# A hybrid decoder step on one core: turned K/V pairs kept in token order for the compression matmuls

## The chip, the cores and the metric

The kernel runs on one core of a Trainium2 chip. The metric is the device time of one execution in microseconds (us). "Us" below are always of this kind; "ns" are nanoseconds. TensorE's matmuls are called PE, its weight loads PEld, VectorE is DVE, ScalarE is ACT, GpSimd is POOL, and SyncE's DMA queue is SPq.

## The reference, cut to what matters

The kernel computes one layer of a decoder for a prompt of 512 tokens and for 8 samples of one new token each, which have 1024 earlier tokens in a paged cache. One of the mixers is a sparse attention. It reads the keys and values of the earlier tokens also in compressed form: blocks of 32 tokens, one every 16 tokens, are each pressed to one key and one value by a small two-layer network.

```
def compress_blocks(rows, pe, w1, w2):          # rows (b, l, g = 2 heads, d = 64)
    chunks = rows.reshape(b, n_chunk, 16, g, d)
    blocks = jnp.concatenate([chunks[:, :-1], chunks[:, 1:]], axis=2)   # 32 tokens
    blocks = blocks + pe[None, None, :, None, :]
    flat = jnp.moveaxis(blocks, 3, 2).reshape(b, n_chunk - 1, g, 32 * d)
    return jax.nn.gelu(flat @ w1) @ w2          # w1 (2048, 128), w2 (128, 64)
```

For a sample there are 63 blocks for each of the two heads, for the prompt 31. All of it is in float32. The first product, `flat @ w1`, is the one that the change touches.

## The kernel before, in words

The kernel runs in five stages, each closed by a barrier of all engines (`close`): `project`, `stream`, `attend`, `mix` and `experts`. Only `stream` is touched. The other stages matter in so far as they come behind it.

`stream` goes over nine sequences in the order `ORDER` (samples 0 and 1, the prompt, samples 2 to 7). The cached rows of a sample come in as two halves of 512 tokens each (`load_half`, four buffers in `w_a`). GpSimd rearranges each half (`sort`, lines 741 and 744). TensorE turns it (`turn`, lines 844 to 856): a unit is four transposes of 128 columns into one PSUM bank, 4 or 5 by turns. Units 0 to 3 of a sequence are keys and values that are to be compressed, the rest are keys of the other branches and of the memory. The banks are emptied by turns by ScalarE (`out`, line 792) and VectorE (`out`, line 579). Units 0 to 3 go into the tile `XT`, the others into `KsT`, `KwT` and `KmT`.

`sort` puts two neighbouring tokens, of 64 channels each, on the 128 partitions, so a "column" of the turned bank is a pair of tokens. A sequence has 512 such pairs for each head. The first product needs for output block n the pairs 8n to 8n + 15, so tap l (of 16) reads the pairs l, l + 8, l + 16 and so on. Before the change, `XT` has for each of K/V, slot of three sequences and head the form [8, 64]: pair number 8m + r lies at [r, m]. The evictions write it that way, by reading the PSUM bank with a step of 8 elements.

`compress` (lines 869 to 886) runs once for every three sequences and for K and V each: 16 taps, each one matmul with the weights `w1[:, q, l, :]` (128 by 128, stationary) and 3 slots x 2 heads x 63 blocks = 378 columns of `XT` as the moving operand, summed in one bank. An f32 matmul shows as two records in the trace. The names of a record give the moving operand first and the stationary one behind it. Group 0 is computed after the third sequence was turned, group 1 after the sixth, and group 2 at the end. VectorE and ScalarE then do the gelu (`gelu`, lines 581 to 593, and `tanh`), and `blocks_k` and `blocks_v` (lines 910 to 921) do the second product.

The position terms `pe` come in through slot 2 of `XT`: GpSimd clears its second half (line 750) and copies 16 pairs of positions into it (line 753), ahead of the first group; a column of the product then holds the bias. The prompt fills only the first half of that slot.

Three lines in other stages turn a tile with every eighth element as the stationary operand: line 1455 (`mixed[0:r, t % 2, k:D:KD]`, KD = 8), line 1481 (the same of `hn`) and line 1925 (the same of `xg`). Line 431 is the first projection, line 1468 the output projection; their operands lie side by side. In `experts`, lines 1777 and 1781 load the expert weights into ten buffers, of which eight lie in `w_a`, `w_b` and `z`, which the stages before it use.

Of the kernel before, what the change touches and what calls it, by code (L numbers as in the profile page):

```python
# [17 lines left out]
BF16 = mybir.dt.bfloat16  # L18
# [6 lines left out]
P = 128  # L25
# [7 lines left out]
R, G = 4, 2  # L33
# [11 lines left out]
NC_S = PAST // 16 - 1  # L45
# [119 lines left out]
class Kernel:  # L165
# [313 lines left out]
    def stream(self):  # L479
# [4 lines left out]
        nc, I, O = self.nc, self.ins, self.outs  # L484
        st = ExitStack()
# [2 lines left out]
        kvc = self.xg.rearrange("p u (c a t d) -> p u c a t d", c=2, a=4, t=2)  # L488
        winK = self.sb("winK", [P, 2, 4, 128], stack=st)
        memK = self.sb("memK", [P, 2, 2, 256], stack=st)  # L490
        XT = self.sb("XT", [P, 2, 3, G, 8, 64], stack=st)
        KsT = self.sb("KsT", [P, 1024], stack=st)
        KwT = self.sb("KwT", [P, 512], stack=st)
        KmT = self.sb("KmT", [P, 2, 256], stack=st)
# [8 lines left out]
        Q = self.sb("Q", [P, NB * 72], stack=st)  # L503
        Qm = self.sb("Qm", [P, 2, NB * 36], stack=st)
        kTn = self.sb("kTn", [P, 2, NB], stack=st)
        zb = XT[0:1, 0, 0, 0, :, :].rearrange("p r m -> p (r m)")[:, 0:256].bitcast(BF16)
        gat = self.sb("gat", [NB, 24], stack=st)
        g64 = self.sb("g64", [64, 3], stack=st)

# [1 line left out]
        v_in, w_in_, zeroed, steps_d, vs_ready, xt_cleared, pe_ready = (S(n) for n in (  # L511
            "v_in", "cmp_w_in", "zeroed", "stream_dve", "vs_ready", "xt_cleared", "pe_ready"))
# [52 lines left out]
        def _(dve):  # L565
# [3 lines left out]
            def out(s):  # L569

                for u in range(1, units[s], 2):
                    dve.wait_ge(turned, first[s] + u + 1)
                    if u < 4:
                        dst = XT[:, u % 2, slot_of[s], :, :, 32 * (u // 2):32 * (u // 2) + 32]
                        src = ps[:, 5, :].rearrange("p (g m r) -> p g r m", g=G, r=8)
                    else:
                        dst = KsT[:, 512:1024] if u == 5 else KmT[:, :, :].rearrange("p a n -> p (a n)")
                        src = ps[:, 5, :]
                    nc.vector.tensor_copy(dst, src).then_inc(out_d, 1)
# [144 lines left out]
        @block.gpsimd  # L724
        def _(pool):
            nc.gpsimd.memset(zb, 0.0).then_inc(zeroed, 1)
            nc.gpsimd.memset(Q[:, :], 0.0).then_inc(zeroed, 1)
            nc.gpsimd.memset(Qm[:, :, :], 0.0).then_inc(zeroed, 1)
            nc.gpsimd.memset(w2pad[:, :, :], 0.0).then_inc(zeroed, 1)
            nc.gpsimd.memset(scb[:, :], 0.0).then_inc(zeroed, 1)  # L730
            nc.gpsimd.memset(imp[:, :, :], 0.0).then_inc(zeroed, 1)

            def sort(i):

                s, hf = HALVES[i]
                self.half_in(pool, i)
                if i >= 2:
                    r, h = HALVES[i - 2]
                    pool.wait_ge(turned, first[r] + 2 * h + 2)
                for c in range(2):  # L740
                    ins = nc.gpsimd.tensor_copy(kvc[:, i % 2, c, :, :, :], raw[:, i % 4, c, :, 0:256].rearrange("p t (a d) -> p a t d", a=4))
                ins.then_inc(sorted_, 1)
                if s < NB:
                    nc.gpsimd.tensor_copy(Vs[:, s, 2 * hf:2 * hf + 2, :, :].rearrange("p c t d -> p (c t) d"),
                                          raw[:, i % 4, :, :, 384:512].rearrange("p c t d -> p (c t) d")).then_inc(vs_ready, 1)

            sort(0)
            sort(1)

            nc.gpsimd.memset(XT[:, :, 2, :, :, 32:64].rearrange("p q g r m -> p q (g r) m"), 0.0).then_inc(xt_cleared, 1)  # L750
            pool.wait_ge(xt_cleared, 1)
            pool.wait_ge(self.w1_in, 32)
            nc.gpsimd.tensor_copy(XT[:, :, 2, 0, :, 32:34], self.pe_pos[:, :, :].rearrange("p q (a r) -> p q r a", r=8)).then_inc(pe_ready, 1)
            sort(2)

            pool.wait_ge(gsig, 1)
            pool.dma_start(self.gate_dram, gat[:, :]).then_inc(gate_out, 16)
            for i in range(3, 6):
                sort(i)
            pool.wait_ge(gate_out, 16)  # L760
            with nc.allow_non_contiguous_dma("192 gates"):
                for b in range(NB):
                    pool.dma_start(g64[H * b:H * b + H, :], self.gate_dram[b].rearrange("(q c) -> c q", q=3)).then_inc(gate_in, 16)
            for i in range(6, len(HALVES)):
                sort(i)
            pool.wait_ge(turned, NUNIT)
            nc.gpsimd.memset(zb2, 0.0).then_inc(zeroed, 1)

        @block.scalar
        def _(act):  # L770
            srcw = I["cache_win"].rearrange("(b p j) c -> b p j c", b=NB, j=4)
            srcm = I["cache_mem"].rearrange("(b p j) c -> b p j c", b=NB, j=2)

            def load(b):
                act.dma_start(winK[:, b % 2, :, :], srcw[b, :, :, 0:128]).then_inc(wk_in[b % 2], 16)
                act.dma_start(memK[:, b % 2, :, :], srcm[b, :, :, 0:256]).then_inc(mk_in[b % 2], 16)

            load(0)
            load(1)
            act.wait_ge(gclamp, 1)  # L780
            nc.scalar.activation(gat[:, :], gat[:, :], ACT.Exp, scale=-1.0).then_inc(gexp, 1)

            def out(s):

                for u in range(0, units[s], 2):
                    act.wait_ge(turned, first[s] + u + 1)
                    if u < 4:
                        dst = XT[:, u % 2, slot_of[s], :, :, 32 * (u // 2):32 * (u // 2) + 32]
                        src = ps[:, 4, :].rearrange("p (g m r) -> p g r m", g=G, r=8)
                    else:  # L790
                        dst, src = KsT[:, 0:512] if u == 4 else KwT[:, :], ps[:, 4, :]
                    nc.scalar.copy(dst, src).then_inc(out_a, 1)
                if s + 2 < NB:
                    act.wait_ge(turned, first[s] + 8)
                    load(s + 2)

            def tanh(j, q):
                act.wait_ge(hx_ready, 2 * j + q + 1)
                nc.scalar.activation(gt[:, q, :], gt[:, q, :], ACT.Tanh, scale=0.7978845608028654).then_inc(he_ready, 1)

            for s in ORDER[0:3]:
                out(s)
            for j in range(2):
                a, b, c = ORDER[3 * j + 3:3 * j + 6]
                tanh(j, 0)
                out(a)
                tanh(j, 1)
                out(b)
                out(c)
            tanh(2, 0)  # L810
            act.wait_ge(steps_d, marks["mmax"])
            nc.scalar.activation(smb[:, :], smb[:, :], ACT.Exp, bias=sst[0:32, 1, 1:2], scale=SCALE,
                                 accum_out=sst[0:32, 1, 2:3]).then_inc(es, 1)
            act.wait_ge(steps_d, marks["wmax"])
            nc.scalar.activation(swb[:, 1:513], swb[:, 1:513], ACT.Exp, bias=sst[:, 2, 1:2], scale=SCALE,
                                 accum_out=sst[:, 2, 2:3]).then_inc(es, 1)
            tanh(2, 1)

            act.wait_ge(steps_d, marks["cmax"])
            nc.scalar.activation(scb[:, 0:NC_S], scb[:, 0:NC_S], ACT.Exp, bias=sst[:, 0, 1:2], scale=SCALE,  # L820
                                 accum_out=sst[:, 0, 2:3]).then_inc(es, 1)
            act.wait_ge(steps_d, marks["smax"])
            nc.scalar.activation(ssb[:, 0:1025], ssb[:, 0:1025], ACT.Exp, bias=sst[:, 3, 1:2], scale=SCALE,
                                 accum_out=sst[:, 3, 2:3]).then_inc(es, 1)

        @block.tensor
        def _(pe):
# [41 lines left out]
            def compress(j, q, taps):  # L869

                if taps[0] == 0:
                    last = ORDER[3 * j + 2]
                    upto = first[last] + min(4, units[last])
                    pe.wait_ge(out_a, upto // 2)
                    pe.wait_ge(out_d, upto // 2)
                    if j == 0:
                        pe.wait_ge(self.w1_in, 32)
                        pe.wait_ge(pe_ready, 1)
                        pe.wait_ge(q_ready, 1)
                    else:  # L880
                        pe.wait_ge(kc_ready if q == 0 else vc_ready, j)
                for l in taps:
                    ins = nc.tensor.matmul(ps[:, 6 + q, 0:NG3], w1[:, q, l, :],  # L883
                                           XT[:, q, :, :, l % 8, l // 8:l // 8 + NC_S].rearrange("p s g m -> p (s g) m"), start=(l == 0), stop=(l == 15))
                if l == 15:
                    ins.then_inc(hid_in_psum, 1)

# [1269 lines left out]
```

## Time and profile before

| what | us |
|---|---|
| median of the three runs | 1154.26 |
| lowest and highest of them | 1147.13, 1156.38 |
| the profiled execution, its own time | 1156.38 |
| its span, from the first to the last instruction | 1154.6 |
| PE busy in the span | 947.3 (82%) |
| PEld busy | 561.5 |
| DVE, ACT, POOL busy | 345.7, 169.3, 108.4 |
| DMA, mean over the span | 237 GB/s |

The profiled execution is one of the three. Busy times of engines overlap, so they do not add up to the span. Matmuls are pipelined: a record lasts from its start to its modelled end, and the next may start before that. So the busy time of a group divided by its records is the distance from one to the next where they stand in a row, and is less than the length of one.

### The profile page before, as it was taken

The page shows a single profiled execution, that of the slowest core. Times are in us where ns is not written, and L with a number is a line of the kernel's source. Part 1 is how long each engine was busy: PE and PEld are TensorE (multiplying, and loading weights), DVE is VectorE, ACT ScalarE, POOL GpSimd, SP SyncE. Part 2 cuts the span into 40 slices and gives each one's busy share as a digit, 9 for nine tenths or more (in the row PEclk, how much of TensorE's full clock was granted, in tenths as well). Part 3 has the DMA queues.
Part 4 walks back from the last instruction along what each step waited for, and adds up shares of the span by engine and source line. Part 5 has one row for each costly group of instructions (what it writes and reads, how often), then busy time and mean ns, then how long its engine had stood idle before and what let it go on. Part 6 is the DMA issues. An engine that isn't in the chain of part 4 may idle for free. (4 is left out here: it accounts for less than half of the span.)

```text
span 1154.6 us, 14003 instructions
## 1 busy us (share of the span) xinstructions
PE 947.3 (82%) x5663; PEld 561.5 (49%) x5663; DVE 345.7 (30%) x788; ACT 169.3 (15%) x403; POOL 108.4 (9%) x128
## 2 busy tenths in 40 slices
PE   4899939999778999979996399988877777777775
PEld 2455415555457777665455255544434334343432
DVE  2322252313336557833534411101111011111110
ACT  1121121212104333420101000000000000000000
POOL 0000023211000000000000101111111111011111
PEclk9999969999977667988996599999999999999998
DMA  9662018568016000035216289999999999999992
GB/s 390 289 198 60 14 55 197 125 153 210 27 33 251 1 1 1 1 146 218 93 54 258 98 345 417 410 415 416 420 414 415 414 413 418 409 412 412 417 387 75
DMA packets 63977, 273.66 MB, mean 237 GB/s; under 512 B 10448, under 2 KB 26639, under 8 KB 38111
## 3 DMA queue, kind: packets, MB, share of 16 engines
q1 hardware_dynamic: 50135, 255.70, 56.7%
q0 software_dynamic: 7376, 12.85, 4.1%
q10 hardware_dynamic: 6400, 4.20, 1.7%
q8 instruction: 46, 0.75, 0.3%
q14 instruction: 20, 0.16, 0.0%
HBM read 266.16 MB, written 19.10 MB: 247 GB/s over the span
## 5 line engine op out<-in xcount | busy, mean ns | idle before, releaser
L1913 PE MATMUL ps<-w_a,xTe 128*64 128x256 f32 x640 | 78.4, 392 | 27.7 <-DMA w_a<-in_w_up 14.6
L1913 PE MATMUL ps<-w_b,xTe 128*64 128x256 f32 x640 | 76.7, 384 | 25.7 <-DMA w_b<-in_w_up 15.6
L431 PE MATMUL ps<-w_b,xT 128*128 128x454 f32 (+1 forms) x240 | 81.8, 552 | 0.7 <-ACT z L403 0.7
L1823 POOL DMA_INDIRECT out_y<-yb,halves x32 | 50.1, 1565 | 296.5 <-ACT yb L2035 293.1
L1913 PEld LDWEIGHTS ps<-w_a,xTe 128*64 128x64 f32 x640 | 45.6, 140 | 57.8 <-DMA w_a<-in_w_up 21.0
L1913 PEld LDWEIGHTS ps<-w_b,xTe 128*64 128x64 f32 x640 | 44.4, 136 | 55.0 <-DMA w_b<-in_w_up 22.9
L2035 ACT ACTIVATE yb<-ps,slot_w 128x512 f32<-128x512 f32 x32 | 22.0, 687 | 287.5 <-PE ps L1938 283.5
L1994 DVE SCALAR_TENSOR_TENSOR gc<-gc,ps 128x256 f32<-128x256 f32 x32 | 13.5, 421 | 162.9 <-ACT gc L2029 162.9
L883 PE MATMUL ps<-XT,w_a 128*128 128x378 f32 x192 | 62.0, 482 | 0.0
L1468 PE MATMUL ps<-w_b,xg 128*128 128x512 f32 x128 | 58.0, 613 | 1.9 <-ACT xg L1538 1.3
L1913 PE MATMUL ps<-z,xTe 128*64 128x256 f32 x384 | 45.8, 384 | 16.4 <-DMA z<-in_w_up 8.5
L1913 PE MATMUL ps<-more,xTe 128*64 128x256 f32 x384 | 45.9, 384 | 16.1 <-DMA more<-in_w_up 9.6
L431 PEld LDWEIGHTS ps<-w_b,xT 128*128 128x128 f32 (+1 forms) x240 | 38.2, 173 | 40.2 <-issue 40.2
L1996 DVE TENSOR_TENSOR hh<-gc,ps 128x256 f32<-128x256 f32 x32 | 13.5, 422 | 145.1 <-PE ps L1913 145.1
L1174 PEld LDWEIGHTS ps<-z,pT 128*128 128x128 f32 x320 | 43.3, 217 | 15.3 <-ACT pT L1314 13.1
L1174 PE MATMUL ps<-z,pT 128*128 128x64 f32 x320 | 46.4, 304 | 2.8 <-DVE pT L1280 2.6
L883 PEld LDWEIGHTS ps<-XT,w_a 128*128 128x128 f32 x192 | 36.1, 190 | 23.2
L2000 DVE COPY hTe<-ps 128x256 f32<-128x256 f32 x32 | 13.6, 425 | 106.3 <-PE ps L1897 106.3
L1913 PEld LDWEIGHTS ps<-z,xTe 128*64 128x64 f32 x384 | 26.9, 136 | 33.5 <-DMA z<-in_w_up 12.1
L1913 PEld LDWEIGHTS ps<-more,xTe 128*64 128x64 f32 x384 | 26.6, 136 | 33.6 <-DMA more<-in_w_up 14.1
L1785 POOL DMA_INDIRECT xg<-hn_dram,pairs x16 | 16.9, 1058 | 272.7 <-DVE pairs L1756 140.7
L2029 ACT ACTIVATE gc<-ps 128x256 f32<-128x256 f32 x32 | 12.3, 384 | 194.6 <-PE ps L1913 194.6
(365 smaller groups left out, 1330.5 us busy)
## 6 DMA issues: line engine op xcount, KB each, us to landing
w_a<-in_w_gate SPq DMA_DIRECT2D x20, 1024.0 KB, 28.0
w_a<-in_w_up SPq DMA_DIRECT2D x20, 1024.0 KB, 28.1
w_a<-in_w_down SPq DMA_DIRECT2D x20, 1024.0 KB, 28.6
w_b<-in_w_gate SPq DMA_DIRECT2D x20, 1024.0 KB, 28.0
w_b<-in_w_up SPq DMA_DIRECT2D x20, 1024.0 KB, 28.6
w_b<-in_w_down SPq DMA_DIRECT2D x20, 1024.0 KB, 27.9
w_a<-in_cache_kv SPq DMA_DIRECT2D x64, 256.0 KB, 5.8
z<-in_w_gate SPq DMA_DIRECT2D x12, 1024.0 KB, 27.8
```

The lines of the kernel that those rows point to most:

```text
L431: ins = nc.tensor.matmul(in_psum(t, a), xT[:, t % 2, k, 0:r], rhs, start=(k == 0), stop=(k == KD - 1))
L883: ins = nc.tensor.matmul(ps[:, 6 + q, 0:NG3], w1[:, q, l, :], XT[:, q, :, :, l % 8, l // 8:l // 8 + NC_S].rearrange("p s g m -> p (s g) m" ...
L1174: ins = nc.tensor.matmul(ps[:, 6, 64 * c:64 * c + 64], pT[:, j, at:at + 128], z[:, k, v:v + 64], **add)
L1468: ins = nc.tensor.matmul(ps[0:r, 4 + a, :], mT[:, k, 0:r], w_out[:, k, 512 * a:512 * a + 512], start=(k == 0), stop=(k == KD - 1))
L1785: pool.indirect_dma_start(out=self.xg[:, p % 2, :], out_offset=None, in_=self.hn_dram, in_offset=bass.IndirectOffsetOnAxis(ap=self.pairs[: ...
L1823: pool.indirect_dma_start(out=rows, out_offset=bass.IndirectOffsetOnAxis(ap=self.halves[:, n:n + 1].bitcast(U32), axis=0), in_=yb[:, slot, ...
L1913: ins = nc.tensor.matmul(ps[h * CAP:h * CAP + CAP, bank, 0:FH], xT[:, n // 2 % 2, k, CAP * slot:CAP * slot + CAP], w[:, k, h * FH:h * FH + ...
L1994: ch.then(nc.vector.scalar_tensor_tensor(gc[:, slot, :], gc[:, slot, :], 1.0, g, ALU.add, ALU.mult))
L1996: nc.vector.tensor_tensor(hh[:, slot, :], gc[:, slot, :], u, ALU.mult).then_inc(hh_ready, 1)
L2000: nc.vector.tensor_copy(hT[:, :, :].rearrange("p k s -> p (k s)"), ps[:, 5, 0:KF * CAP]).then_inc(hT_ready, 1)
L2029: nc.scalar.activation(gc[:, n % 2, :], ps[0:2 * CAP, n % 2, 0:FH], ACT.Tanh, scale=0.5).then_inc(ge_ready, 1)
L2035: nc.scalar.activation(yb[:, n % 2, :], ps[0:2 * CAP, 6 + n % 2, :], ACT.Copy, scale=self.slot_w[:, n:n + 1]).then_inc(y_copied, 1)
```

## The change

`XT` is kept in the order in which the turned pairs come: its last axes [8, 64] become one axis of 512, pair number as it is. The evictions of units 0 to 3 copy their bank without rearranging it. The clearing of the second half of slot 2 and the copy of the positions follow. The matmul of `compress` now takes for tap l the columns l, l + 8, up to l + 8 x 62 of each slot and head. The small tile of zeros `zb` lies in the same place in the new form. Nothing else changes.

```diff
@@ stream
-        XT = self.sb("XT", [P, 2, 3, G, 8, 64], stack=st)
+        XT = self.sb("XT", [P, 2, 3, G, 512], stack=st)
...
-        zb = XT[0:1, 0, 0, 0, :, :].rearrange("p r m -> p (r m)")[:, 0:256].bitcast(BF16)
+        zb = XT[0:1, 0, 0, 0, 0:256].bitcast(BF16)
@@ vector, out(s); the same on scalar with ps[:, 4, :]
-                        dst = XT[:, u % 2, slot_of[s], :, :, 32 * (u // 2):32 * (u // 2) + 32]
-                        src = ps[:, 5, :].rearrange("p (g m r) -> p g r m", g=G, r=8)
+                        dst = XT[:, u % 2, slot_of[s], :, 256 * (u // 2):256 * (u // 2) + 256]
+                        src = ps[:, 5, :].rearrange("p (g n) -> p g n", g=G)
@@ gpsimd
-            nc.gpsimd.memset(XT[:, :, 2, :, :, 32:64].rearrange("p q g r m -> p q (g r) m"), 0.0).then_inc(xt_cleared, 1)
+            nc.gpsimd.memset(XT[:, :, 2, :, 256:512], 0.0).then_inc(xt_cleared, 1)
...
-            nc.gpsimd.tensor_copy(XT[:, :, 2, 0, :, 32:34], self.pe_pos[:, :, :].rearrange("p q (a r) -> p q r a", r=8)).then_inc(pe_ready, 1)
+            nc.gpsimd.tensor_copy(XT[:, :, 2, 0, 256:272], self.pe_pos[:, :, :]).then_inc(pe_ready, 1)
@@ tensor, compress
                     ins = nc.tensor.matmul(ps[:, 6 + q, 0:NG3], w1[:, q, l, :],
-                                           XT[:, q, :, :, l % 8, l // 8:l // 8 + NC_S].rearrange("p s g m -> p (s g) m"), start=(l == 0), stop=(l == 15))
+                                           XT[:, q, :, :, :].rearrange("p s g n -> p (s g) n")[:, :, l:l + 8 * (NC_S - 1) + 1:8], start=(l == 0), stop=(l == 15))
```

## Rows read from the trace of the kernel before

**Rows 1.** The page's slices of 28.9 us: busy share and granted clock, in tenths.

```profile
PE   4899939999778999979996399988877777777775
PEclk9999969999977667988996599999999999999998
```

**Rows 2.** Windows: us from:to, length, busy us of each engine, clock, DMA, GB/s.

```profile
core 0: us, PE busy (x) PEld busy (x) DVE busy (x) ACT busy (x) POOL busy (x), PEclk, DMA share, GB/s
165.00:190.20 25.20, 21.36 (x113) 12.72 (x113) 11.62 (x22) 6.78 (x11) 12.25 (x25) 0.83 0.68 165
190.20:200.50 10.30, 10.30 (x34) 6.22 (x34) 0.00 (x0) 0.00 (x0) 7.07 (x13) 1.00 1.06 219
200.50:300.00 99.50, 94.72 (x445) 54.94 (x444) 33.56 (x62) 17.04 (x31) 17.78 (x31) 1.00 0.64 153
```

**Rows 3.** Groups by line and form, 165 to 325 us: busy us, mean ns, idle before.

```profile
L883 PE MATMUL ps<-XT,w_a 128*128 128x378 f32 x192 | 62.0, 482 | 0.0
L883 PEld LDWEIGHTS ps<-XT,w_a 128*128 128x128 f32 x192 | 36.1, 190 | 23.2
...
L579 DVE COPY XT<-ps 128x512 f32<-128x512 f32 x17 | 11.7, 691 | 40.3 <-PE ps L844 40.3
L792 ACT COPY XT<-ps 128x512 f32<-128x512 f32 x17 | 9.9, 584 | 39.4 <-PE ps L844 37.1 <-issue 2.2
...
L579 DVE COPY KmT<-ps 128x512 f32<-128x512 f32 x8 | 5.5, 692 | 6.0 <-PE ps L856 6.0
L579 DVE COPY KsT<-ps 128x512 f32<-128x512 f32 x8 | 5.5, 692 | 6.0 <-PE ps L848 6.0
...
L792 ACT COPY KsT<-ps 128x512 f32<-128x512 f32 x8 | 4.7, 586 | 12.8 <-PE ps L848 12.8
L792 ACT COPY KwT<-ps 128x512 f32<-128x512 f32 x8 | 4.7, 586 | 6.0 <-PE ps L852 6.0
```

**Rows 4.** The chain that ended last, in time: start us, us, what.

```profile
660.46 9.46 PE ps L1913 x64
...
743.79 2.56 SPq L1777
...
750.95 2.71 SPq L1781
```

**Rows 5.** Waits of PE, 200 to 330 us: us in total, times, longest.

```profile
PE ps L844 <- POOL xg L741: 2.1, 2, 1.7
PE ps L844 <- ACT XT L792: 1.1, 3, 0.5
PE ps L898 <- DVE KmT L579: 0.5, 2, 0.3
```

**Rows 6.** Operations on GpSimd by line: duration ns min/median/max, start us, forms.

```profile
L750 POOL MEMSET XT<- x1: 942/942/942, 170.2 to 170.2; 128x1024 f32 x1
L753 POOL COPY XT<-pe_pos x1: 213/213/213, 171.2 to 171.2; 128x32 f32<-128x32 f32 x1
L727 POOL MEMSET Q<- x1: 573/573/573, 165.3 to 165.3; 128x576 f32 x1
L729 POOL MEMSET w2pad<- x1: 302/302/302, 166.4 to 166.4; 128x256 f32 x1
```

**Rows 7.** Matmul records by line, columns as in Rows 6.

```profile
L914 PE MATMUL ps<-gx,w2pad x12: 322/322/326, 225.0 to 304.3; 128*128 128x189 f32 x12
L883 PE MATMUL ps<-XT,w_a x192: 479/481/585, 190.2 to 308.0; 128*128 128x378 f32 x192
L1468 PE MATMUL ps<-w_b,xg x128: 592/592/1221, 534.7 to 600.2; 128*128 128x512 f32 x128
```

**Rows 8.** Weight loads by line, as Rows 6; last, a timeline's row: start us, us.

```profile
L431 PEld LDWEIGHTS ps<-w_in,xT x80: 89/190/192, 60.3 to 149.0; 128*128 128x128 f32 x64, 128*8 128x8 f32 x16
L844 PEld LDWEIGHTS ps<-consts,xg x136: 137/141/230, 169.5 to 280.9; 128*128 128x128 f32 x136
L848 PEld LDWEIGHTS ps<-consts,w_a x64: 137/140/143, 173.9 to 282.3; 128*128 128x128 f32 x64
L1455 PEld LDWEIGHTS ps<-consts,mixed x40: 180/189/205, 523.1 to 601.5; 128*128 128x128 f32 x32, 8*128 8x128 f32 x8
L1925 PEld LDWEIGHTS ps<-consts,xg x128: 185/193/231, 656.6 to 1103.4; 128*128 128x128 f32 x128
...
523.10 0.97 PEld L1455 LDWEIGHTS ps<-consts,mixed 128*128 128x128 f32 x8 [1.19 <-DVE mixed L1615]
```

More of the change, by code:

```diff
@@ L787, in out @@
                     if u < 4:
-                        dst = XT[:, u % 2, slot_of[s], :, :, 32 * (u // 2):32 * (u // 2) + 32]
-                        src = ps[:, 4, :].rearrange("p (g m r) -> p g r m", g=G, r=8)
+                        dst = XT[:, u % 2, slot_of[s], :, 256 * (u // 2):256 * (u // 2) + 256]
+                        src = ps[:, 4, :].rearrange("p (g n) -> p g n", g=G)
                     else:
```

## The prediction

> **What bounds the kernel now.** I read the page's slices first, to find where the changed lines run and at which clock [rows 1]. The compression matmuls of line 883 lie between 190 and 308 us, the granted clock is 1.00 there, and PE is busy nearly throughout. The windows say so more sharply [rows 2]: from 190.2 to 200.5 us TensorE is busy for all of 10.30 us, and from 200.5 to 300 us for 94.72 of 99.5. So this stage is bound by TensorE, and what line 883 costs lies on the path. The groups by line [rows 3] give the size: 192 records of line 883, 62.0 us busy, which is 62.0/192 = 323 ns from one to the next. There are 96 calls (3 groups of sequences, 2 for K and V, 16 taps), so each f32 product is two records, each with 378 columns streamed. The weight loads beside them (36.1 us) lie under the streams.
>
> Does a delay here reach the end? A barrier closes the stage, and the expert weights, whose loads end the kernel, come in only after it. The chain that ended last begins with TensorE work at 660 us and runs on loads from line 1777 and 1781 from 743 us [rows 4]. The buffers of those loads are the ones that this stage and the next ones still use, so nothing of them can start earlier, and a microsecond lost at line 883 is a microsecond at the end, less what idle time of TensorE swallows it. That cover is small: after the first group TensorE waited in this stage 2.1 us for GpSimd's sorting, which a later TensorE would find done, and 1.1 and 0.5 us for evictions, which would be as late again [rows 5]. I take 2.1 us as cover.
>
> **The change, part by part.** It adds and removes no instruction, no wait and no transfer. Bytes and counts stay; only the order of the elements inside XT changes.
>
> (1) Evictions, 17 on ScalarE and 17 on VectorE. They now read PSUM with a step of 8 elements and write runs of 32; after, both sides are plain runs. What the step costs is in the same table, since the same loop also evicts plain runs [rows 3]: VectorE 691 ns for XT against 692 and 692 for KmT and KsT, ScalarE 584 against 586 and 586. The step costs nothing today, so its removal gives nothing: 34 x 0 = 0. The bound on the gain, should it be there, is TensorE's wait for these evictions, 1.1 + 0.5 = 1.6 us [rows 5].
>
> (2) GpSimd: the clearing of half a slot (1024 elements a partition) takes 942 ns, and plain clearings of 576 and 256 elements take 573 and 302 [rows 6]. Their line is (573 - 302)/320 = 0.85 ns an element, and carried to 1024 it gives 573 + 448 x 0.85 = 952 ns. So the stepped form costs no more than a plain one. The copy of the positions is 213 ns. Both run at 170 to 171 us, 19 us ahead of the first use. Nothing.
>
> (3) The stream of XT into TensorE, the one edit that could matter. Before, the 63 columns of a sequence lie side by side for each tap; after, neighbouring columns are 8 elements, 32 bytes, apart. 192 records of 378 columns. No matmul of this trace streams a stepped moving operand, so the price has to be bounded by neighbours.
>
> Pace of a plain stream: records with 189, 378 and 512 columns at full clock last 322, 481 and 592 ns [rows 7], which is (592 - 322)/(512 - 189) = 0.84 ns a column, two cycles at 2.4 GHz. Each column of 4 bytes has 0.84 ns to be fetched.
>
> Pace of a stepped fetch by the same engine: the transposes of line 1455, 1481 and 1925 load their stationary operand as `k:D:KD`, one element in eight, the very step of 32 bytes. Such a load of 128 columns takes 189 ns in the median (minimum 180) at line 1455 and 193 at line 1925, and eight in a row take 0.97 us, so (0.97 - 0.19)/7 = 0.111 us apart, 0.87 ns a column at most [rows 8]. The loads of line 431 and 883 of 128 columns, from side by side, take 190 ns too [rows 8]. So a load with a step of 32 bytes keeps the same pace as a plain f32 load, and that pace, 0.84 to 0.87 ns a column, is the pace of the moving stream. I take the stepped stream as costing what the plain one does: 192 x 0 = 0. The lower bound is zero as well, for the plain stream runs at its pace already and a step cannot hasten it.
>
> The upper bounds. One group of loads is faster: plain transposes of line 844 and 848 take 141 ns a load [rows 8]. Against these a step costs 189 - 141 = 48 ns in 128 columns, 0.38 ns a column. If the moving side paid that on top of its pace, a record would grow by 378 x 0.38 = 142 ns, and 192 of them by 27 us. The far bound is that each stepped column takes two turns of 0.84 ns: 378 x 0.84 = 318 ns a record, 61 us in all. Between these ends I choose by the nearest row: the same engine, the same memory, the same type and the very step, at the pace that the stream needs, with no loss. It is a load and no stream, which is why the two bounds keep a chance.
>
> The Trainium skill (Advanced Engine Details and Errata, SBUF Cachelines) says that SBUF has lines of 16 bytes and that an access which goes to another line each time pays a penalty; two hits on a line are needed to hide the latency. With 32 bytes of step every column is such an access. By that rule the change makes the stage slower, by up to the far bound above; by the rows on loads it does not. The traces bear the rule out only in the 48 ns between line 1455 and line 844.
>
> The sum: 0 (evictions) + 0 (GpSimd) + 0 (stream) = 0. The profiled execution took 1156.4 us, 2.1 above the median of 1154.3; the sum is nothing in either, so I forecast the median, rounded: 1154.0.
>
> **The rivals.**
> *The stepped stream runs at half pace.* Place: line 883. For it: no record of a stepped stream exists here, and the weight loads of the next record read SBUF at the same time [rows 2]. Against it: the loads of [rows 8]. Price 61 - 2 = 59 us, time 1154 + 59 = 1213. It decides from small amounts: 1% of the time and the cover are 11.5 + 2.1 = 13.6 us, over 192 records 71 ns, 0.19 ns a column. So any pace above about 1.03 ns a column is a slower kernel. The rule of the Trainium skill named above (Advanced Engine Details and Errata, SBUF Cachelines) would be this one at its full price.
> *A part price.* The 0.38 ns a column between stepped and plain transposing loads comes on top. 27 - 2 = 25 us, time 1179. For it: these loads differ in nothing but the step. Against it: they are loads at a pace that the f32 stream never has, and the excess vanishes against line 431.
> *The evictions get faster.* XT's evictions read and write plain runs. Gain at most 1.6 us, 1152; against it stands that they already cost what plain ones do. It can't be told from the forecast by the time. A gain above 1% would need something that no row shows.
>
> **How the numbers follow.** No measurable change 70% (evictions a little faster included), part price 10%, half pace 15%, other losses 2%, a gain above 1% 3%. The forecast is the likeliest, 1154. About 1% is what a measurement of this kernel can tell from no change: its own three runs span 1147.1 to 1156.4. So faster 0.03, same 0.70, slower 0.10 + 0.15 + 0.02 = 0.27. The low end is 1144, a little below the lowest run; the high end takes in the part price with some microseconds of scatter, 1186, and leaves out the half pace (15%) and the odd gains. The forecast's own range is 1144 to 1162.
>
> **What would show it.** In the profile after, line 883 should again have 192 records with a median of 481 ns and 62 us busy, and the evictions 691 and 584 ns. If step (3) is wrong, the records of line 883 are longer or further apart: 62 us become 89 or 123 us, idle time appears nowhere, the stages behind start later by as much with their own lengths unchanged, and the loads of the next cache halves wait longer for TensorE. If step (1) is wrong, XT's evictions fall below 692 and 586 ns. The weight loads of line 883 should stay at 190 ns; if they grow, the two read paths disturb each other. What would make the prediction wrong is that the stream's read path, unlike the load's, can't fetch columns 32 bytes apart in 0.84 ns each.

## The result, and the profile after

The kernel became slower: 1213.3 us in the median of four runs (1212.4 to 1214.1), against 1150.7 of four of the kernel before (1138.3 to 1156.4). The ratio is 1.058, with a 95% interval of 1.049 to 1.068; ratios here and below leave out executions that lie more than 1.5% above the fastest one of their kernel, so they differ a little from those of the medians. The execution of the profile below took 1218.8 us and is not one of the four. The forecast was no change, 1154, with a range from 1144 to 1186. The rival at half pace had stood at 1213.

| what | before | after |
|---|---|---|
| median | 1150.7 | 1213.3 |
| the profiled execution, its span | 1154.6 | 1217.0 |
| line 883, busy (192 records) | 62.0 | 131.3 |
| line 883, one record | 482 ns | 859 ns |
| distance from one to the next, busy / 192 | 323 ns | 684 ns |
| first transpose of `attend` starts at | 342.5 | 415.0 |

The first rows are from the groups by line and form of the kernel after, 165 to 390 us (busy us, mean ns of one, idle time before). They answer to [rows 3].

```profile
L883 PE MATMUL ps<-XT,w_a 128*128 128x378 f32 x192 | 131.3, 859 | 0.0
L883 PEld LDWEIGHTS ps<-XT,w_a 128*128 128x128 f32 x192 | 39.5, 208 | 85.6 <-issue 85.6
...
L844 PE MATMUL ps<-consts,xg 128*128 128x128 f32 x136 | 23.1, 301 | 4.1 <-POOL xg L741 2.4 <-ACT XT L792 1.7
...
L579 DVE COPY XT<-ps 128x512 f32<-128x512 f32 x17 | 11.7, 691 | 63.8 <-PE ps L844 63.8
...
L792 ACT COPY XT<-ps 128x512 f32<-128x512 f32 x17 | 9.9, 583 | 62.1 <-PE ps L844 60.3 <-issue 1.8
```

Counts and shapes are the same as before, and so are the lengths of the evictions. Line 883's own records have grown by 377 ns each, and their distance by 361. Beside that the plain transposes of lines 848, 852 and 856 were busy for 21.8 us instead of 20.2. The idle time ahead of the evictions has grown from 40 to 63 us. It is TensorE that they wait for.

Windows of the kernel after follow (length, busy us of each engine, granted clock, DMA share, GB/s). The first is a stretch of group 0, the second of group 2.

```profile
192.00:202.30 10.30, 10.30 (x18) 3.26 (x17) 0.00 (x0) 0.00 (x0) 5.20 (x10) 1.00 1.05 223
...
357.27:371.00 13.73, 13.73 (x23) 4.34 (x22) 2.90 (x9) 1.41 (x4) 0.00 (x0) 1.00 0.00 0
```

In 10.3 us TensorE now starts 18 records where [rows 2] had 34. It is busy throughout, at the full clock. Beside group 0 the DMA engines moved 223 GB/s, beside group 2 nothing, and a row of the timeline (start us, us, what) gives group 2 the same pace:

```profile
357.27 13.82 PE L883 MATMUL ps<-XT,w_a 128*128 128x378 f32 x20
```

The last of the 20 is 0.86 us long, so (13.82 - 0.86)/19 = 0.682 us from one to the next, with no transfer going. Transfers have no part in the loss.

From the changed line on the delay is passed to the stages behind. The starts of `attend` differ by 72.5 us: 69.3 from line 883, 1.8 that were there before the first record of it (192.0 against 190.2 us), and a rest of 1.4, for which the 1.6 us of those transposes would do. The whole spans differ by 62.4 only. The two windows below, one of each kernel, are `attend` between the same two operations.

```profile
342.50:509.60 167.10, 150.04 (x940) 121.12 (x941) 109.39 (x249) 66.88 (x213) 1.51 (x3) 0.78 0.14 50
```

```profile
415.00:572.80 157.80, 140.75 (x940) 114.04 (x941) 108.82 (x248) 66.77 (x213) 1.48 (x3) 0.83 0.14 53
```

The same 940 matmul records took 167.1 us at a granted clock of 0.78 and 157.8 at 0.83. All of `attend`, up to the first record of `mix`, took 180.6 us before and 171.3 after. In the runs below it took from 165.1 to 188.8 us, and both ends belong to kernels whose stream has a step of 4 elements (windows of the two):

```profile
409.90:575.00 165.10, 146.68 (x996) 119.30 (x996) 113.96 (x264) 66.96 (x214) 2.06 (x5) 0.84 0.23 89
```

```profile
411.70:600.50 188.80, 170.64 (x997) 138.25 (x997) 114.61 (x265) 67.06 (x214) 2.06 (x5) 0.72 0.20 78
```

So its length goes with the clock granted in it, and not with the step of the stream. Whether a later start helps it to a higher clock now and then was not tried, and so it stays open why the medians differ by 62.6 us (by 57 against the 1156.4 of thirteen later executions of the kernel before) and line 883 by 69.3. The kernel before scatters by over 1% with the clock too: one execution took 1165.1 us at a mean clock of 0.904, another 1147.4 at 0.924.

### The profile page after: what moved, and what is told of

The parts are those of the page before. It is cut to its first block and busy times, and to the rows that moved or that the text cites. A ratio compares the mean times of both kernels' runs of the same rounds, so it can differ in the third digit from the quotient of the medians.

```text
span 1217.0 us, 14003 instructions
## 1 busy us (share of the span) xinstructions
PE 1011.0 (83%) x5663; PEld 560.7 (46%) x5663; DVE 345.1 (28%) x788; ACT 169.1 (14%) x403; POOL 108.2 (9%) x128
## 5 line engine op out<-in xcount | busy, mean ns | idle before, releaser
L883 PE MATMUL ps<-XT,w_a 128*128 128x378 f32 x192 | 131.3, 859 | 0.0
L883 PEld LDWEIGHTS ps<-XT,w_a 128*128 128x128 f32 x192 | 39.5, 208 | 85.6 <-issue 85.6
L1174 PEld LDWEIGHTS ps<-z,pT 128*128 128x128 f32 x320 | 39.3, 200 | 14.0 <-ACT pT L1314 12.1
L1174 PE MATMUL ps<-z,pT 128*128 128x64 f32 x320 | 42.2, 286 | 3.1 <-DVE pT L1280 2.9
L1303 ACT ACTIVATE xg<-ps,stt 128x256 f32<-128x256 f32 (+3 forms) x80 | 40.4, 522 | 1.4 <-DVE stt L1235 1.2
```

Source lines behind the costliest of these rows:

```text
L1174: ins = nc.tensor.matmul(ps[:, 6, 64 * c:64 * c + 64], pT[:, j, at:at + 128], z[:, k, v:v + 64], **add)
L1303: ins = nc.scalar.activation(pr[:, i // n, i % n, :], sc[:, i // n, i % n, :], ACT.Exp, bias=stt[:, u % 2, 1, i:i + 1], scale=SCALE, accum ...
```

## The experiments

The theory after the result: the moving operand's step is the whole price, since an f32 stream has 0.84 ns for a column and a fetch from a new place takes longer. Its rivals are a loss in the new storing order or the evictions, a loss from the weight loads beside the stream, and a cost that comes only with large steps.

**Step 1 in the new order.**

```diff
-  XT[:, q, :, :, :].rearrange("p s g n -> p (s g) n")[:, :, l:l + 8 * (NC_S - 1) + 1:8]
+  XT[:, q, :, :, :].rearrange("p s g n -> p (s g) n")[:, :, l:l + (NC_S - 1) + 1]
```

> The changed kernel, but line 883 streams 63 neighbouring columns of each slot and head instead of every eighth: the stored order, the evictions and GpSimd's work are those of the change, the step alone is gone (the compressed blocks are therefore other numbers). If the step of the moving operand is the whole price: line 883 back at 192 x 323 ns = 62 us, records of 481 ns, time as before (1138 to 1156 us). If the new storing order or the evictions carry part of it, line 883 or the stage stays longer: above 1165 us.

**Step 2** (`l:l + 2 * (NC_S - 1) + 1:2` in the same place).

> As the run with step 1, but with a step of 2 elements (8 bytes) in the moving operand. Theory A, that what costs is a fetch 16 or more bytes from the last: two columns still share 16 bytes, so 62 us at line 883 and 481 ns a record. Theory B, that any step costs the same, as it does in the transposing loads before (step 2 at line 1897: 196 ns, step 8 at line 1925: 193 ns, no step: 141 ns): 131 us and 858 ns a record.

**Step 4** (`l:l + 4 * (NC_S - 1) + 1:4`).

> The same with a step of 4 elements (16 bytes). Theory A and theory B: the full price, 131 us at line 883. Theory C, that only steps of 32 bytes or more meet a conflict: 62 us.

**Step 3** (`l:l + 3 * (NC_S - 1) + 1:3`), sent later, when the first three were known.

> The changed kernel with a step of 3 elements (12 bytes; other numbers in the compressed blocks): four columns touch three stretches of 16 bytes. Theory P, fetches of a new stretch are made at a steady pace of one in about 1.75 ns beside the columns' 0.84: 0.75 x 1.75 = 1.31 ns a column, 192 x 505 = 97 us. Theory S, each column that goes to a new stretch costs the full 1.8 ns and each other one 0.84: 1.57 ns, 115 us (it would have given 96 us for step 2, where 66 was measured, so it stands ill). Theory F, every step over 8 bytes costs the same: 129 us.

The groups by line of these four, in the order of steps 1, 2, 3, 4:

```profile
L883 PE MATMUL ps<-XT,w_a 128*128 128x378 f32 x192 | 62.8, 485 | 0.0
```

```profile
L883 PE MATMUL ps<-XT,w_a 128*128 128x378 f32 x192 | 66.0, 501 | 0.0
```

```profile
L883 PE MATMUL ps<-XT,w_a 128*128 128x378 f32 x192 | 97.5, 673 | 0.0
```

```profile
L883 PE MATMUL ps<-XT,w_a 128*128 128x378 f32 x192 | 129.0, 846 | 0.0
```

Busy time over 192 x 378 columns gives the price of a column:

| step, elements (bytes) | line 883, us | ns a column | new stretches of 16 bytes a column |
|---|---|---|---|
| 1 (4) | 62.8 | 0.87 | 0.25 |
| 2 (8) | 66.0 | 0.91 | 0.5 |
| 3 (12) | 97.5 | 1.34 | 0.75 |
| 4 (16) | 129.0 | 1.78 | 1 |
| 8 (32), the change | 131.3 | 1.81 | 1 |

With step 1 the new order costs what the old one did, so neither the order nor the evictions have a part (62.8 against 62.0 us). Theory A had 62 us for step 2, 4 less than measured. The rest follows theory P: a column takes 0.84 to 0.87 ns or, where that is longer, its share of 1.78 ns for each new stretch of 16 bytes. The 1.78 is the price of step 4 itself. For step 2 it gives 0.5 x 1.78 = 0.89 (0.91 measured), for step 3 0.75 x 1.78 = 1.33 (1.34 measured), and only step 3 was foretold from the others: 97 us, and 97.5 came. For step 8 it gives 1.78, where 1.81 was measured; the difference of 2 us is not explained. A price that grows with the distance in bytes and stops growing at 16 would give the same numbers, and no run here tells the two apart. Theory S (115 us for step 3) and theory F (129 us) fall, and so do B (131 us for step 2) and C (62 us for step 4).

The Trainium skill (Advanced Engine Details and Errata, SBUF Cachelines) has lines of 16 bytes in SBUF and wants two hits on a line for full performance. These runs agree with it: with a step of 2 each line is hit twice and a column costs 0.91 ns, with a step of 4 once and it costs 1.78.

The times of the runs with steps 1, 2 and 4 (1787, 1799 and 1851 us) say nothing on this question, so the time expected for step 1 could not be tested. With other numbers in the compressed blocks a further loop of `experts` ran behind the 32 regular ones (line 1968, 1024 records with step 1, none in the kernel before), most likely because the tokens took other experts. With step 3 it did not run, and the time was 1179.4 us. The start of `attend` lies ahead of that: 343.5, 347.6 and 409.9 us, and 378.4 for step 3.

**The whole computation at steps 2 and 4.** XT holds pair 8m + r at [r // s, m, r % s]. The edit for s = 2, shortened, with the place of the moving operand in its last line (for 4, put 4, 256 and 128:256):

```diff
+  dst = XT[:, u % 2, slot_of[s], :, :].rearrange("p g (a m b) -> p g a m b", m=64, b=2)[:, :, :, 32 * (u // 2):32 * (u // 2) + 32, :]
+  src = ps[:, 5, :].rearrange("p (g m a b) -> p g a m b", g=G, m=32, b=2)
...
+  nc.gpsimd.memset(XT[:, :, 2, :, :].rearrange("p q g (a n) -> p q (g a) n", n=128)[:, :, :, 64:128], 0.0)
...
+  at = l % 8 // 2 * 128 + l // 8 * 2 + l % 2        # the matmul takes [at : at + 2 * 62 + 1 : 2]
```

> The whole computation, with XT in a form between the two: pair 8m + r lies at [r // 2, m, r % 2], so that the moving operand of a tap has a step of 2 elements and the evictions still rearrange. From the run with step 2 and other numbers: line 883 at 66 us, 3 to 4 us more than before, and a time that can't be told from before (ratio 0.99 to 1.01). If that run was cheap only because of its other data: up to 131 us and 1213 us.

> The same with pair 8m + r at [r // 4, m, r % 4]: a step of 4 elements, all else as in the run with the step of 2. Line 883 at 129 us and a time of about 1211 us (ratio 1.05 to 1.07), as the changed kernel. If the changed kernel's loss were in how its evictions or its order of pairs meet the stream, and not in the step, it would stay near 1150 us.

Step 2: 1153.4 us in the median of ten runs against 1156.4 of the kernel before, ratio 0.9995 (0.995 to 1.004), line 883 at 66.1 us. Step 4: 1215.7 against the same 1156.4, ratio 1.051 (1.043 to 1.058), line 883 at 129.0 us. Both as expected. These two differ in whether a tap reads every second or every fourth element and in the order of storing that goes with it. Line 883 differs by 62.9 us between them and the medians by 62.3: the price of the stream arrives at the end. Their evictions took 691 (VectorE) and 584 ns (ScalarE) in both.

**Each product in two halves.**

```diff
-  ins = nc.tensor.matmul(ps[:, 6 + q, 0:NG3], w1[:, q, l, :], XT..., start=(l == 0), stop=(l == 15))
+  for c in range(2):
+      ins = nc.tensor.matmul(ps[:, 6 + q, 189 * c:189 * c + 189], w1[:, q, l, :], XT...[:, 3 * c:3 * c + 3, l:l + 8 * (NC_S - 1) + 1:8], ...)
```

> The changed kernel with each tap's product cut into two of 189 columns, so 384 records and 384 weight loads; step 8 as in the change. If the price is one of the columns alone, line 883 stays near 131 us (0.5 x 684 = 342 ns a record, 1.81 ns a column). If part of it is paid once a record or comes from the weight load beside it (208 ns where it was 190), the sum grows: each 10 ns a record are 2 us more, and a loss made wholly of the load's disturbance would double to 200 us.

```profile
L884 PE MATMUL ps<-XT,w_a 128*128 128x189 f32 x384 | 132.1, 521 | 0.0
L884 PEld LDWEIGHTS ps<-XT,w_a 128*128 128x128 f32 x384 | 79.6, 208 | 49.6
```

In the groups by line, twice the records and twice the loads add 0.8 us to 131.3. The price is one of the columns, not of the record and not of the loads beside it. The single execution took 1224.1 us, 5.3 more than the profiled one of the changed kernel. Its `attend` was 6.0 us longer, at a granted clock of 0.79 instead of 0.82.

**Why a stepped load had looked free.** Three runs take the stationary side.

```diff
-  matmul(ps[:, 6 + q, 0:NG3], w1[:, q, l, :], ...)
+  matmul(ps[:, 6 + q, 0:NG3], w1[:, q, :, :].rearrange("p l n -> p (l n)")[:, l:l + 8 * 127 + 1:8], ...)
```

> The kernel before (plain stream), but the stationary operand of line 883 is taken with a step of 8 elements out of the 16 taps of its weights, so that the weights are other numbers. My prediction held that a stepped load keeps the pace of a plain f32 load: load records of 190 ns and a time as before. The rival: a load in an f32 product slows with the step as the stream does, by 128 columns x about 0.97 ns = 124 ns, to about 310 ns; under a stream of 315 ns that would just be hidden, so that the time would stay near 1150 us either way and only the load's records tell.

The same with a step of 2 (`[:, 64 * l:64 * l + 2 * 127 + 1:2]`):

> The kernel before with the weights of line 883 taken with a step of 2 elements (other numbers). If loads follow the same law as streams (a new stretch of 16 bytes every 1.75 ns beside the 0.84 ns a column), a step of 2 is all but free: 190 to 196 ns. If any step costs a load: about 313 ns.

The loads by line (ns min/median/max, first and last start us, forms), with a step of 8, then of 2:

```profile
L883 PEld LDWEIGHTS ps<-XT,w_a x192: 312/313/338, 190.4 to 307.9; 128*128 128x128 f32 x192
```

```profile
L883 PEld LDWEIGHTS ps<-XT,w_a x192: 193/196/197, 190.2 to 308.9; 128*128 128x128 f32 x192
```

A load in an f32 product with a step of 8 takes 313 ns instead of 190, which is 123/128 = 0.96 ns a column more. The stream's own growth is (684 - 323)/378 = 0.96 ns a column. It is the same price on both sides, and with a step of 2 it is nearly nothing on both (196 ns). The time stayed (1146.7 and 1158.0 us, single executions; 1156.6 and 1155.9 for the kernel before beside them), as a load of 313 ns still fits into the 323 from one record to the next: line 883 was busy 62.6 and 62.0 us.

The third run puts the question to the very line on which the prediction leaned.

```diff
-  nc.tensor.transpose(ps[:, 2 + k // 4, ...], mixed[0:r, t % 2, k:D:KD], ident(r))
+  nc.tensor.matmul(ps[:, 2 + k // 4, ...], mixed[0:r, t % 2, k:D:KD], ident(r), start=True, stop=True)
```

> The kernel before, with the eight transposes of line 1455 made products with the identity (same operands, same step of 8 in the stationary one, two records each). It asks why the stepped loads of that line (189 ns) misled me. Theory K, a transposing load and the load of an f32 product are different in kind: line 1455's loads go to about 313 ns, as in the run with stepped weights. Theory L, line 1455 is cheap for its place or its tile: its loads stay at 189 ns. The time stays within 1% either way: 40 more records and 80 x 120 ns are 10 us at most.

```profile
L1455 PEld LDWEIGHTS ps<-consts,mixed x80: 307/337/338, 522.4 to 613.9; 128*128 128x128 f32 x64, 8*128 8x128 f32 x16
...
522.36 3.90 PEld L1455 LDWEIGHTS ps<-consts,mixed 128*128 128x128 f32 x16 [0.33 <-issue]
570.16 4.08 PEld L1455 LDWEIGHTS ps<-consts,mixed 128*128 128x128 f32 x16 [0.24 <-issue]
```

By line, and last two rows of the timeline. Same tile, same step, same place: 337 ns a load where the transposes had 189 [rows 8], somewhat more than the 313 that theory K named. From one to the next it is (3.90 - 0.34)/15 = 0.237 us in the first set, at a mean clock of 0.71, and (4.08 - 0.33)/15 = 0.250 in the other, at a clock of 1.00, instead of 0.111. That is 1.85 to 1.95 ns a column. Theory K holds.

The single execution took 1169.1 us against 1155.9 of the kernel before, more than the 10 us expected at most. The reason stands in `mix`, where the edit lies (windows of it, the kernel before and this run):

```profile
523.10:656.70 133.60, 102.85 (x489) 64.53 (x489) 56.01 (x169) 12.98 (x25) 2.15 (x2) 0.79 0.32 126
```

```profile
522.40:669.40 147.00, 116.10 (x530) 78.00 (x529) 56.13 (x169) 12.78 (x25) 2.14 (x2) 0.83 0.28 111
```

`mix` is 13.4 us longer; in every other run it took 132.0 to 133.6. Line 1455 itself was busy for 19.7 us instead of 5.3. Here no long stream hides the loads, and they reach the time. Part of it is their doubled number (80 instead of 40) and the rest the step; a product turn without a step, which would part the two, was not run.

**Both operands stepped** (the changed kernel with the stepped weights of the run above).

> The changed kernel with its weights stepped by 8 as well (other numbers). If load and stream read by ways of their own, and only the load's own length grows, it lies at 313 to 335 ns under a stream of 684 ns and line 883 stays at 131 us. If the two share what a stepped fetch uses up, the stream slows by what the load takes: 684 + 123 ns a record, 155 us.

```profile
L883 PE MATMUL ps<-XT,w_a 128*128 128x378 f32 x192 | 132.1, 862 | 0.0
L883 PEld LDWEIGHTS ps<-XT,w_a 128*128 128x128 f32 x192 | 59.6, 313 | 66.8 <-issue 66.7
```

The stream stays at 132.1 us beside loads of 313 ns (groups by line). Stepped fetches of the load and of the stream do not add up; each pays for itself. The execution took 1234.8 us, but `attend` started at 415.3, as in the changed kernel (415.0); `attend` then took 188.7 us at a granted clock of 0.72, where it had taken 171.3 at 0.82.

No run points to a kernel faster than the one before: it already streams XT at a step of 1.

## Why the prediction was wrong

**What bounds the kernel** was right. Line 883 lay on the path, no idle time in its stage swallowed its growth, and `attend` started 72.5 us later. `mix` and `experts` started 63.2 and 62.2 us later, as `attend` ran at a higher clock in that profile. The cover of 2.1 us did not come off: TensorE's waits for sorting were 2.4 us after. Sorting itself is held back by TensorE's turns (GpSimd's wait for them grew from 30 to 81 us in the profiled runs), so it is as late as TensorE is.

**Step (1), the evictions,** was right: 691 and 583 ns after, against 691 and 584. **Step (2), GpSimd,** too: the clearing took 942 ns again, the copy 210 instead of 213.

**Step (3) failed, and with it the forecast.** It said that "a load with a step of 32 bytes keeps the same pace as a plain f32 load" and took the stepped stream to cost "192 x 0 = 0". The rows were read rightly and compared wrongly. The stepped loads of lines 1455 and 1925 belong to transposes, the plain loads of lines 431 and 883 to f32 products, and these are two kinds. Within each kind the step shows at once: 141 to 189 ns for transposing loads, 190 to 313 ns for loads of a product. The two middle numbers are both near 190 and mean different things: a stepped load of the one kind and a plain load of the other. The comparison of like with like stood in the same rows and was used only as a part price: 48 ns on transposing loads. Read as the only clean pair with and without a step, it said that a step costs something, and spoke against zero as the likeliest case.

The far bound had the right place and cause and was somewhat small. It took two turns of 0.84 ns a column, 318 ns a record and 61 us; measured were 361 ns and 69.3 us, as a column costs 1.81 ns and not 1.68. Whole turns are not the law either, as a step of 3 costs 1.34 ns. That the time of this rival, 1213, met the measured median of 1213.3 is luck: its 61 us were 8 too few, the 2 us of cover that it took off did not show, and what made up for both is that the medians moved by 62.6 us only, from a start of 1150.7 and not 1154. The kernel before has run at 1138 to 1166 in all. With a step that costs both kinds of load something, the rival deserved more than 15%. The rule on SBUF lines in the Trainium skill (Advanced Engine Details and Errata, SBUF Cachelines) had spoken for it, and the runs bear that out on both of TensorE's operands: 1.81 ns a streamed column and 1.85 to 1.95 ns a loaded one at 32 bytes.

**The signs** that the prediction named for this failure came: line 883 grew past 123 us, no idle time appeared on TensorE's streams there, and the stages behind started later. That they would keep their own lengths did not hold for `attend`, whose clock had changed.

## What to carry to other kernels

In an f32 product, keep both operands of TensorE within a step of two elements: a step of 4 or of 8 doubled the time of the stream here, and a step of 3 cost half as much again. If data must be rearranged, do it in the eviction from PSUM, where a step of 8 elements cost nothing on either engine. When a price is carried from one row to another, take a pair that differs in the one thing asked about, before a pair that happens to agree in its number.

## What the runs showed that was not expected

The price of a step goes by new stretches of 16 bytes, up to the rival named above, and is a steady pace: 1.78 ns each, so 0.91, 1.34 and 1.78 ns a column at steps of 2, 3 and 4 elements.

Transposing loads are another kind: plain 141 ns and stepped 189 ns for 128 columns, against 190 and 313 in an f32 product. A step of 2 costs a transposing load as much as one of 8 (196 ns at line 1897), but a product's load next to nothing (196 against 190). The kernel before had such a product's load in its own trace, at line 1895, which takes the same tile as line 1897: 196 ns as well. Why the two kinds differ was not tried.

Plain weight loads beside a stepped stream took 208 ns instead of 190, and 197 beside the stream with a step of 3. The two do touch each other, but it can't be seen in the time.
